# Two-layer hybrid network on one core: the attention output's scaling and the first convolution taps moved from VectorE to ScalarE

### Which function is being tuned?

```python
def hybrid_mixer(x, w_in, sc_conv_w, attn_sink, cc_conv_w, cc_conv_b, cc_ln_g, cc_ln_b, w_out):
    z = x @ w_in
    sc_b, sc_c, sc_h, q, k, v, cc_a, cc_gate = jnp.split(z, IN_OFFSETS, axis=-1)
    y_sc = sc_b * depthwise_conv(sc_c * sc_h, sc_conv_w)          # 256 channels, 3 taps
    q, k = rope(q), rope(k)                                       # 8 and 2 heads of 64
    y_att = banded_window_attention(q, k, v, attn_sink)           # blocks of 128, softmax with a sink
    u = cc_a * jax.nn.sigmoid(cc_gate)
    u = depthwise_conv(u, cc_conv_w) + cc_conv_b                  # 256 channels, 31 taps
    y_cc = jax.nn.silu(layer_norm(u, cc_ln_g, cc_ln_b))
    return jnp.concatenate([y_sc, y_att, y_cc], axis=-1) @ w_out
```

### What does the change do?

Three pieces of work go from VectorE to ScalarE. The first tap of each half of the wide convolution (with the bias) and the first tap of each half of the short one become ScalarE activations of the form scale x input + bias. The scaling of the attention output, one VectorE instruction of 128x256 for each half block, becomes four ScalarE activations of 128x64, one for each head, placed after the exponentials of the next half block. ScalarE also enters the wide convolution's program earlier, before it copies the values `v`.

```diff
 VectorE, short_conv
             for n, _ in enumerate(self.steps(), 1):
-                self.wait_ge()
-                if n == 1:
-                    self.ts(z[1], sp[:, j, 0:512], k.col(("sc", l, 0), j), None, ALU.mult).then_inc(*self.up())
-                elif n in (3, 5):
+                self.wait_ge(*([("scf", l, j)] if n == 3 else []))
+                if n in (3, 5):
 VectorE, wide_conv
-            self.wait_ge()
-            self.ts(ac, cp[:, j, 0:512], k.col(("cc", l, 0), j), k.col(("cc_b", l), j), ALU.mult, ALU.add).then_inc(*self.up())
             for w in range(1, 31):
-                self.wait_ge()
+                self.wait_ge(*([("acf", l, j)] if w == 1 else []))
 VectorE, weights
-        self.e.reciprocal(s[:, 16:20], s[:, 8:12]).then_inc(*self.up())
+        self.e.reciprocal(s[:, 16:20], s[:, 8:12]).then_inc(*self.up(("arc", (l, nb, half))))
 VectorE, values
-        self.wait_ge(("ao", at), *([("aot", l, nb - 1)] if nb and half == 0 else []))
-        self.tt(BY_HALF(k.ao[:, :], half), BY_HALF(k.bank(("ao", at))[:, :], half),
-                BY_PAIR(s[:, 16:20]).unsqueeze(3).broadcast_to([128, 2, 2, 64]), ALU.mult).then_inc(
-            *self.up(("aon", l, nb, half), ("free", ("ao", at))))
 ScalarE, mixer
+        self.wide = self.wide_conv(l)
+        self.taps(10)
         used = [self.take() for _ in range(2)]
         self.value(l, 0)
...
         self.value(l, 1)
-        self.wide = self.wide_conv(l)
-        self.taps(10)
 ScalarE, short_conv
-            yield from self.steps()
+            for n, _ in enumerate(self.steps(), 1):
+                if n == 1:
+                    self.wait_ge(("scz", l, j))
+                    self.act(z[1], k.scp[:, :].rearrange("p (j n) -> p j n", j=2)[:, j, 0:512], ACT.Identity,
+                             scale=k.col(("sc", l, 0), j)).then_inc(*self.up(("scf", l, j)))
+                yield
 ScalarE, wide_conv
-        for _ in range(60):
+        cp = k.ccp[:, :].rearrange("p (j n) -> p j n", j=2)
+        for n in range(60):
+            if n in (0, 28):
+                j = n // 28
+                self.wait_ge(("cuu", l, j))
+                self.act(HALF(k.acc, j), cp[:, j, 0:512], ACT.Identity, bias=k.col(("cc_b", l), j),
+                         scale=k.col(("cc", l, 0), j)).then_inc(*self.up(("acf", l, j)))
             yield
 ScalarE, attention
             self.weights(l, *at)
+            if held:
+                self.scaled(l, *held)
             held = at
             yield
         yield from self.values(l, *held)
+        self.scaled(l, *held)
         self.copy_ao(l, 3)
+    def scaled(self, l, nb, half, k0, nk):
+        k = self.k
+        at = (l, nb, half)
+        s = k.sm[(2 * nb + half) % 2]
+        self.wait_ge(("ao", at), ("arc", at), *([("aot", l, nb - 1)] if nb and half == 0 else []))
+        for i, (_, _, h) in enumerate(HEADS[half]):
+            x = slice(64 * h, 64 * h + 64)
+            self.act(k.ao[:, x], k.bank(("ao", at))[:, x], ACT.Identity, scale=s[:, 16 + i:17 + i]).then_inc(
+                *self.up(*([("aon", l, nb, half), ("free", ("ao", at))] if i == 3 else [])))
```

More of the change, by code:

```diff
@@ L2200, in weights @@
         self.wait_ge()
-        self.e.reciprocal(s[:, 16:20], s[:, 8:12]).then_inc(*self.up())
+        self.e.reciprocal(s[:, 16:20], s[:, 8:12]).then_inc(*self.up(("arc", (l, nb, half))))
     def values(self, l, nb, half, k0, nk):
-        k = self.k
-        at = (l, nb, half)
-        s = k.sm[(2 * nb + half) % 2]
         for i in range(3):
```

### Where does the old version spend its time?

One profiled execution on the slowest core, in us unless ns is written; L12 is line 12 of the kernel. 1 busy time (PEld: TensorE's weight loads), 2 busy tenths in 40 slices (PEclk: granted clock), 3 DMA queues, 4 the chain that ended last, 5 costly groups with the idle time before them and its releaser, 6 DMA issues. The chain is left out here.

```text
span 3289.3 us, 57764 instructions
## 1 busy us (share of the span) xinstructions
PE 3168.2 (96%) x24360; PEld 2527.0 (77%) x24360; DVE 1720.0 (52%) x2622; ACT 1089.7 (33%) x1599; POOL 155.8 (5%) x204
## 2 busy tenths in 40 slices
PE   6999999999999999999999899999999999899998
PEld 5777666777776677888887678888888887688887
DVE  6756654566556644643335965333533247853324
ACT  4343233334433322333322443231233223533321
POOL 1000000010000000000001000000000000000000
PEclk9999899999999999999999999999999999999999
DMA  6223223232222111322332213223222322122232
GB/s 232 84 90 104 79 72 98 97 106 85 90 85 75 57 55 64 122 97 93 100 109 88 74 52 102 98 96 109 90 98 94 115 80 100 41 86 99 96 109 77
DMA packets 83554, 304.10 MB, mean 92 GB/s; under 512 B 9680, under 2 KB 9952, under 8 KB 83296
## 3 DMA queue, kind: packets, MB, share of 16 engines
q1 hardware_dynamic: 78064, 283.11, 25.6%
q0 software_dynamic: 5232, 17.31, 1.5%
HBM read 295.66 MB, written 4.72 MB: 91 GB/s over the span
## 5 line engine op out<-in xcount | busy, mean ns | idle before, releaser
L583 PE MATMUL bank<-hh,whi 128*128 128x512 f32 (+1 forms) x2704 | 1063.8, 393 | 19.4 <-DVE hl L1270 5.8
L584 PE MATMUL bank<-hl,whi 128*128 128x512 f32 (+1 forms) x2704 | 1027.0, 380 | 0.0
L585 PE MATMUL bank<-hh,wlo 128*128 128x512 f32 (+1 forms) x2704 | 1026.7, 380 | 0.0
L1270 DVE TENSOR_TENSOR wlo<-raw,whi 128x1024 fp32r<-128x1024 f32 x498 | 610.4, 1226 | 725.1 <-ACT whi L2227 652.8
L2227 ACT CAST whi<-raw 128x1024 fp32r<-128x1024 f32 x498 | 523.5, 1051 | 736.0 <-PE bank L585 690.6
L583 PEld LDWEIGHTS bank<-hh,whi 128*128 128x128 f32 x2704 | 512.5, 190 | 145.6 <-issue 28.1
L585 PEld LDWEIGHTS bank<-hh,wlo 128*128 128x128 f32 x2704 | 512.8, 190 | 97.7
L584 PEld LDWEIGHTS bank<-hl,whi 128*128 128x128 f32 x2704 | 513.3, 190 | 86.5 <-issue 3.0
L583 PE MATMUL bank<-whi,fh 128*128 128x512 f32 x704 | 274.4, 390 | 0.0
L585 PE MATMUL bank<-whi,fl 128*128 128x512 f32 x704 | 273.9, 389 | 0.0
L584 PE MATMUL bank<-wlo,fh 128*128 128x512 f32 x704 | 273.9, 389 | 0.0
(11 more groups left out here) (341 smaller groups left out, 3333.9 us busy)
## 6 DMA issues: line engine op xcount, KB each, us to landing
raw<-in_W SPq DMA_DIRECT2D x514, 512.0 KB, 3.3
bc<-in_ln_g POOLq DMA_DIRECT2D x6, 512.0 KB, 3.9
bc<-in_ln_b POOLq DMA_DIRECT2D x6, 512.0 KB, 5.8
xn<-in_x SPq DMA_DIRECT2D x4, 512.0 KB, 9.4
mrg<-in_W SPq DMA_DIRECT2D x2, 1024.0 KB, 12.9
AR<-in_W SPq DMA_DIRECT2D x2, 1024.0 KB, 18.0
xn<-in_x POOLq DMA_DIRECT2D x4, 512.0 KB, 5.1
xd<-xn POOLq DMA_DIRECT2D x4, 512.0 KB, 3.1
```

The costliest lines, as they stand in the source:

```text
L583: e.matmul(out, ah, bh, start=first, stop=False, skip_group_check=True)
L584: e.matmul(out, ah, bl, start=False, stop=False, skip_group_check=True)
L585: return e.matmul(out, al, bh, start=False, stop=last, skip_group_check=True)
L1270: return self.e.tensor_tensor(o, a, b, op)
```

### How long did it take before?

| | |
|---|---|
| Time, median of 3 runs | 3290.79 us (3290.03 to 3295.49) |
| The profiled execution's own time / its span | 3291.08 us / 3289.3 us |
| Mean granted TensorE clock | 0.989 of full speed |
| TensorE (PE) busy | 3168.2 us, 96% |
| VectorE (DVE) busy | 1720.0 us, 52% |
| ScalarE (ACT) busy | 1089.7 us, 33% |
| GpSimd (POOL) busy | 155.8 us, 5% |

### What was predicted before the run?

The prediction took VectorE's long queue to hold the mixers while TensorE fills the rest with projections. Of 2.2 + 2.2 + 6.8 = 11.2 us removed it counted on half, 5.6 us off 3290.8, so 3285.2 us, between 3277 and 3294.

### Did it help?

Change in run time: +0.22%.

| | before | changed |
|---|---|---|
| Time, median (lowest to highest) | 3293.8 us (3290.03 to 3297.11), 7 runs | 3301.8 us (3294.43 to 3304.41), 7 runs |
| Ratio of the times, 95% interval | | 1.0022 (1.0013 to 1.0031) |
| Span of the profiled execution | 3289.3 us | 3298.8 us |

The move of the work took place as planned. The first lines of the changed kernel's page, busy us of each engine: VectorE is down by 10.4 us from 1720.0, ScalarE up by 22.8 us from 1089.7.

The account below looks back on a forecast made before the run.

Parts of the forecast that it names:

- VectorE's queue holds the mixers, and what leaves it comes back by half: Both mixer stretches: VectorE's long queue holds the mixer; of 11.2 us taken from it, half, 5.6 us, comes back.
- The delay of the scaling: Mixers: scaling behind the next block's four exponentials delays ScalarE's next weight cast and the turning; no separate price.
- the 11.2 us: VectorE's relief over both layers: first wide taps 2.2, first short taps 2.2, sixteen scalings 6.8 us.
- ScalarE is half idle (61.6 of 125 us), so it can take 25 us more: Mixers: ScalarE takes eight tap passes, 5.5 us, and 64 scalings at 0.3 us each, 19 us.
- The strongest way to the other side: ScalarE's added 25 us delay weight copies and casts, 0.6 us per 16 half blocks: +9 us, 3300 us; slower 0.13.
- took every tap off VectorE as a saving: Convolutions: four first wide taps of 546 ns and four short ones priced alike leave VectorE, 2.2 + 2.2 us.

### Why was the prediction wrong?

**The outcome.** Forecast were 3285.2 us (3277 to 3294) and a chance of 0.13 for slower. The kernel became slower: 3301.8 us against 3293.8 us, ratio 1.0022. The main cause is the place of one half block's scaling in ScalarE's order. In each of the two mixers, TensorE comes to turn the third block while ScalarE still has the wide convolution's activations, two table loads and four exponentials ahead of the second half block's scaling, and TensorE stands for 4.2 us. (To turn a block is to transpose the attention output `ao` of 128 tokens; a half block is four of its eight heads.) From about 1 us before that instruction to 2 us after it the changed kernel falls back by 5.5 and 5.8 us against the kernel before. With only that half block of eight scaled on VectorE the kernel took 3293.2 us (ratio to before 1.0001), and with the scaling ahead of the exponentials, all else equal, 3291.0 us (0.9994).

**That VectorE's queue holds the mixers, and what leaves it comes back by half: right in direction, too large in size.** TensorE's waits for VectorE's row maxima in the first mixer fell from 5.4 to 3.5 us. Up to the turning of the third block the changed kernel gained 3.4 us in the first mixer and 4.8 us in the second (from 2782 us of the time before). The forecast counted on 5.6 us in all. But even where no stop follows, the gain doesn't last: with the scaling ahead of the exponentials the ratio to before was 0.9994 (0.9986 to 1.0003), where 5.6 us off would be 0.9983. In that kernel's first mixer TensorE came to the third block's turning 1.9 us earlier, but ScalarE began its next exponentials when it had before (1932.42 against 1932.40 us), TensorE waited 1.78 us for the turned weights, and its next product started at 1937.36 against 1937.35 us.

Nor is all of the 8.2 us work saved. In the kernel before, matrix products just ahead of that turning ran at the half clock: the windows from 1922 to 1930 us show a granted clock of 0.79 before and 1.00 in the changed kernel, and the changed kernel gains 1.2 of its 3.4 us there. In the changed kernel such a stretch follows the stop instead: the window from 1936 to 1942 us shows 0.72 against 1.00 before:

```profile
1922.00:1930.00 8.00, 5.65 (x41) 4.57 (x42) 6.29 (x9) 5.53 (x8) 0.00 (x0) 0.79 0.05 7
...
1936.00:1942.00 6.00, 5.70 (x53) 4.21 (x52) 2.69 (x5) 4.75 (x14) 0.00 (x0) 1.00 0.28 90
```

```profile
1922.00:1930.00 8.00, 5.66 (x67) 4.57 (x66) 6.54 (x11) 4.79 (x7) 0.00 (x0) 1.00 0.00 0
1930.00:1936.00 6.00, 2.81 (x14) 1.27 (x12) 3.61 (x13) 5.75 (x14) 0.00 (x0) 1.00 0.28 89
1936.00:1942.00 6.00, 4.98 (x20) 4.01 (x20) 0.69 (x1) 3.26 (x8) 0.00 (x0) 0.72 0.00 0
```

The first of these fences is the kernel before, the second the changed one. The clock's part thus moves rather than grows: the stop of 4.2 us is followed by about 1.2 us lost at the half clock, 5.5 us in all, and the half-clock stretch that stood ahead of it is missing. Over the whole execution the mean granted clock is 0.989 in both kernels.

**The delay of the scaling: the step that failed.** The prediction named it: the scaling "now stands behind the next block's four exponentials". It was given no price of its own but folded into the half of the 11.2 us that was not counted on. It had to be priced as start on ScalarE against the time at which TensorE needs the result, one half block at a time. Only one of the other three turnings of a mixer starts later for it: the fourth block's, by 0.5 us in each mixer, in every kernel with the scaling on ScalarE. For the second half of the third block the trace of the kernel before had all the numbers but the length of the scaling itself. VectorE scaled at 1929.33 and TensorE turned at 1933.18, so 3.4 us of slack stood after the end of the scaling. On ScalarE, the table load, the two activations with their casts, the second table load and the exponentials ran from 1927.01 to 1935.15. With the measured 0.93 us for a half block's scaling, it would end at about 1936.1, which is 2.9 us after TensorE comes to it, or more when TensorE comes earlier because VectorE is relieved. Twice that is 5.8 us, as much as the whole gain that was forecast. The lines of the kernel before:

```profile
1927.01 1.28 ACT L2222 ACT_TABLE_LOAD   x1
...
1931.11 1.28 ACT L2222 ACT_TABLE_LOAD   x1
...
1934.94 0.21 ACT L2222 ACTIVATE sm<-sm 128x4 f32<-128x4 f32 x1
```

**That ScalarE is half idle (61.6 of 125 us), so it can take 25 us more.** The amount was well sized: 22.8 us were added. The sixteen scalings cost 0.93 us each rather than the 1.2 us of the estimate, since four activations of 315 ns overlap when they stand together; the first wide taps took 820 ns instead of 690. The conclusion was wrong: idle time averaged over 125 us says nothing of the 8 us from 1927 to 1935, in which ScalarE has no gap.

The Trainium skill, ScalarE: Activation LUTs, section What ACT_TABLE_LOAD costs, gives about 1283 ns for a table load and about 1380 ns more for a drain. The trace agrees on the first (1.28 us) and not on the second: in the changed kernel the load at 1931.88 follows a cast that ends at 1931.86, and the exponential after it begins at 1933.18, so each of the two loads in that queue cost 1.3 us. The Trainium skill, on the same page (ScalarE: Activation LUTs), section Table sets: the hidden batching unit, says that cheap functions such as identity are in every set. The trace agrees: the changed kernel has 32 table loads, as many as the kernel before.

**The strongest way to the other side: right time, wrong place.** It said that ScalarE's added work would hold back weight casts and copies by about 0.6 us in each of 16 half blocks, for 3300 us. The time was 3301.8 us. But the loss isn't spread: most of it is two stops at the turning of `ao`. That the time came out near 3300 us is luck. Doing the same added work in another order brought 10.8 us back, so its amount is not what costs.

**Parts of the change.** The scaling alone on ScalarE gave 3303.2 us, ratio 1.0029. The taps alone gave 3292.7 us, ratio 0.9997, although they take 4 x 0.546 + 4 x 0.486 = 4.1 us from VectorE: VectorE now waits 1.29 us for the first wide tap, which it did in 0.55 us itself, so everything behind it comes 0.7 us later and TensorE waits 0.75 us for the keys `kn` in each mixer. It has no such wait in the kernels with the taps on VectorE. TensorE's waits for the row maxima barely move (4.9 us against 5.4 us). The forecast took every tap off VectorE as a saving and gave the handover no price.

**What stays open.** From end to end the first mixer adds 2.3 us and the second, from 2782 us on, 1.6 us; measured were +8.0 us by the medians. In the profiled pair (+9.5 us) the rest is +3.0 us ahead of the first mixer and +2.5 us at the start of the second, where ScalarE's casts wait for weights from memory (4.12 us at one of them in the changed kernel, 2.10 us before); these two differ from trace to trace with the same instructions on TensorE. Of the second, 0.7 us is the wait for the keys and belongs to the change; whether more of the rest does was not separated. By the medians, changing the order alone brings back more than the whole loss: with the scaling set ahead of the exponentials 10.8 us came back.

### What carries over to other kernels?

Before work is moved to an engine that looks idle, write down for each use of its result when the engine would reach it in its own order and when the consumer needs it; the worst single pair decides, not the shares. Look first for places where that engine ends another task in one unbroken queue, here table loads, activations and casts of a neighbouring convolution. If the move hurts, try the order before undoing it: setting the short scaling ahead of the long exponentials added no work and took the whole loss away, but even then the 10 us taken from VectorE gave nothing that could be told from before. And the first link of a dependent chain whose input has only just been made was a poor thing to hand over: the engine that runs the chain waited for it longer than it had needed to do it.

### What did the hardware show that was not expected?

Four ScalarE activations of 64 columns out of PSUM, 315 ns each by their own duration, took 0.93 us together, 0.33 us less than their sum: they start some 0.2 us apart. With a per-partition scale alone a 512-column activation took 726 ns, and with scale and bias from per-partition columns 820 ns.
